# Other banks for the fourth branch's gates, and another order of VectorE's work in the token mixer

**Profiler page.** One profiled execution on the slowest core, in us unless ns is written; L12 is line 12 of the kernel. 1 busy time (PEld: TensorE's weight loads), 2 busy tenths in 40 slices (PEclk: granted clock), 3 DMA queues, 4 the chain that ended last, 5 costly groups with the idle time before them and its releaser, 6 DMA issues.

```text
span 1560.8 us, 21965 instructions
## 1 busy us (share of the span) xinstructions
PE 1486.8 (95%) x7752; PEld 1247.2 (80%) x7752; DVE 1294.0 (83%) x1826; ACT 976.5 (63%) x1237; POOL 9.0 (1%) x28
## 2 busy tenths in 40 slices
PE   7998989999999998998999999999999999999995
PEld 6886767899998976676888888888888888888884
DVE  6989885777446968966899899999999999999994
ACT  6554424534434745334788778887787887877872
POOL 0000000000000000000000000000000000000000
PEclk9999999999999999998899999999999999999997
DMA  7453344365654434444499898998988989889991
GB/s 260 148 161 108 108 135 152 120 214 189 188 182 142 150 121 135 135 135 189 173 377 362 330 360 336 353 360 336 355 351 342 352 336 362 344 346 358 356 372 54
DMA packets 106304, 385.75 MB, mean 247 GB/s; under 512 B 6272, under 2 KB 48512, under 8 KB 72448
## 3 DMA queue, kind: packets, MB, share of 16 engines
q1 hardware_dynamic: 106240, 384.92, 67.3%
HBM read 383.84 MB, written 1.05 MB: 247 GB/s over the span
## 4 chain that ended last, share of the span: by engine, by line
PE 82%; DVE 11%; ACT 2%; issue 2%; DMA 1%; SPq 0%; POOL 0%; DVEq 0%; ACTq 0%; POOLq 0%
PE bank L1604 25%; PE bank L1606 24%; PE bank L1605 24%; DVE low L1101 2%; PE bank L2062 2%; PE bank L2104 1%; ACT high L514 1%; PE bank L1791 1%; PE bank L2081 1%; DMA raw<-w_in_dram 1%; DVE ca L1176 1%; PE bank L1623 1%; PE bank L1851 1%; DVE bu L1078 1%; DVE H L1236 1%
## 5 line engine op out<-in xcount | busy, mean ns | idle before, releaser
L1604 PE MATMUL bank<-high,hT_hi 128*128 128x512 f32 (+1 forms) x1216 | 470.8, 387 | 17.2 <-DVE G L1236 8.3
L1606 PE MATMUL bank<-low,hT_hi 128*128 128x512 f32 (+1 forms) x1216 | 459.8, 378 | 0.0
L1605 PE MATMUL bank<-high,hT_lo 128*128 128x512 f32 (+1 forms) x1216 | 458.4, 377 | 0.0
L514 ACT ACTIVATE high<-raw 128x2048 fp32r<-128x2048 f32 x99 | 189.6, 1915 | 319.9 <-PE bank L1606 315.1
L1106 DVE TENSOR_TENSOR low<-raw_odd,high 128x1024 fp32r<-128x1024 f32 x264 | 317.2, 1222 | 29.4 <-ACT high L523 21.7
L1106 DVE TENSOR_TENSOR low<-raw,high 128x1024 fp32r<-128x1024 f32 x264 | 316.9, 1223 | 28.6 <-ACT high L523 20.7
L1101 DVE TENSOR_TENSOR low<-raw,high 128x2048 fp32r<-128x2048 f32 x99 | 226.6, 2289 | 118.1 <-ACT high L514 117.7
L523 ACT ACTIVATE high<-raw 128x1024 fp32r<-128x1024 f32 x264 | 279.0, 1060 | 69.5 <-PE bank L1606 47.4
L523 ACT ACTIVATE high<-raw_odd 128x1024 fp32r<-128x1024 f32 x264 | 279.3, 1060 | 67.2 <-PE bank L1606 42.8
L1604 PEld LDWEIGHTS bank<-high,hT_hi 128*128 128x128 f32 x1216 | 232.8, 191 | 63.2 <-issue 24.9
L1606 PEld LDWEIGHTS bank<-low,hT_hi 128*128 128x128 f32 x1216 | 232.0, 191 | 42.3
(11 more groups left out here) (278 smaller groups left out, 1347.6 us busy)
## 6 DMA issues: line engine op xcount, KB each, us to landing
raw<-moe_w_dram SPq DMA_DIRECT2D x132, 1024.0 KB, 6.7
raw_odd<-moe_w_dram SPq DMA_DIRECT2D x132, 1024.0 KB, 6.7
raw<-w_in_dram SPq DMA_DIRECT2D x50, 1024.0 KB, 5.2
raw<-ffn_w_dram SPq DMA_DIRECT2D x33, 1024.0 KB, 5.3
raw<-w_branch_dram SPq DMA_DIRECT2D x8, 1024.0 KB, 5.0
raw<-w_out_dram SPq DMA_DIRECT2D x8, 1024.0 KB, 5.0
X<-x_dram SPq DMA_DIRECT2D x2, 512.0 KB, 4.3
out_dram<-X SPq DMA_DIRECT2D x4, 256.0 KB, 3.2
```

What stands on the lines that cost most here:

```text
L514: act.activation(high[:, s, :], raw[:, s, :], ACT.Copy).then_inc(hi_ready[s], 1)
L1604: pe.matmul(dst, w[0], m[0], start=start, stop=False, skip_group_check=True)
L1605: pe.matmul(dst, w[1], m[0], start=False, stop=False, skip_group_check=True)
L1606: return pe.matmul(dst, w[0], m[1], start=False, stop=stop, skip_group_check=True)
```

**Starting point.**

| what | us |
|---|---|
| time, median of 3 (lowest to highest) | 1559.33 (1559.12 to 1560.92) |
| the profiled execution: its own time | 1562.6 |
| its span in the profile | 1560.8 |
| TensorE busy | 1486.8 (95%) |
| VectorE busy | 1294.0 (83%) |
| ScalarE busy | 976.5 (63%) |
| mean granted TensorE clock | 0.974 of full |

**Computes.**

```python
for i in range(DEPTH):                       # DEPTH = 2
    h = rms_norm(x, g_mix[i])
    proj = h @ w_in[i]                       # 1024 -> 2308 branch inputs and 4 x 1024 gate logits
    ...
    y_s5 = s5_ssm(u_s5, ...)                 # complex diagonal scan along the sequence
    y_s5 = jax.nn.gelu(y_s5)
    y_s5 = y_s5 * jax.nn.sigmoid(y_s5 @ s5_w_glu[i])
    y_fox = forgetting_attention(qf, kf, vf, log_f)
    y_conv = conformer_conv(conv_ab, ...)
    y_sb = stick_breaking_attention(qs, ks_, vs)
    gates = jax.nn.sigmoid(gate_logit.reshape(bsz, seq, N_BRANCH, D_MODEL))
    merged = jnp.sum(gates * jnp.einsum("blnc,ncd->blnd", ys, w_branch[i]), axis=2)
    x = x + merged @ w_out[i]
    h = rms_norm(x, g_ffn[i])
    x = x + ffn                              # swiglu, or moe_ffn in the second layer
```

**Change tried.**

- The gate logits of the fourth branch (`n` = 3, S5) go to banks 6, 7, 0, 1 in place of 0, 1, 2, 3, and so does that branch's projection. For their first half TensorE no longer waits for VectorE's `gated` of the branch before; for the second half it waits for the first half of that branch. The small product of the S5 gate (`glu`) moves from bank 6 to bank 5.
- VectorE's list in the mixer has `scan[0].first()` ahead of unit 16's split, `soft(0)` ahead of `scan[1].first()`, `scan[1].last()` ahead of unit 20's split and `apply_gates(1, 0)` ahead of `soft(1)`.
- The rows of a norm are scaled in two halves of 512 columns, each with its own signal, and TensorE's transposes start on a half. The transposes of M go by block of rows first, each behind its own wait.
- At the start the second and the third unit are each loaded one place earlier relative to the parameter and constant tables, and ScalarE computes the S5 angles of the first layer after the first two units' high parts.

```diff
         END_BANK = (7, 0, 1, 2)
+        def gate_bank(n, half, b):
+            return 2 * half + b if n < 3 else (6, 7, 0, 1)[2 * half + b]
         PROJ_BANK = (5, 1, 2, 3, 0, 1, 2, 3, 5)
...
-                    if l == 0 and j == 0:
+                    if l == 0 and j == 1:
                         sp.dma_start(PR[:, 0, N_EARLY:], params[:, N_EARLY:N_PARAM]).then_inc(params_loaded[0], 16)
-                    if l == 0 and j == 1:
+                    if l == 0 and j == 2:
                         sp.dma_start(C[:, P + 1:], consts[:, P + 1:N_STAY]).then_inc(consts_loaded, 16)
                         sp.dma_start(M[:, 0, 0:2 * P], consts[:, N_STAY:]).then_inc(masks_loaded, 16)
-                    if l == 0 and j == 2:
                         sp.dma_start(PR[:, 1, :], params[:, N_PARAM:]).then_inc(params_loaded[1], 16)
...
                 for b in range(NB):
+                    total, factor = stat[:, 4 + b:5 + b], stat[:, 6 + b:7 + b]
                     pool.wait_ge(squared, 4 * r + 2 * b + 1)
-                    step(pool.tensor_scalar(stat[:, 4 + b:5 + b], stat[:, 2 * b:2 * b + 1], D * EPS, None, ALU.add))
+                    step(pool.tensor_scalar(total, stat[:, 2 * b:2 * b + 1], D * EPS, None, ALU.add))
                     pool.wait_ge(squared, 4 * r + 2 * b + 2)
-                    total, factor = stat[:, 4 + b:5 + b], stat[:, 6 + b:7 + b]
                     step(pool.tensor_tensor(total, total, stat[:, 2 * b + 1:2 * b + 2], ALU.add))
...
                 if l == 0:
-                    s5_angles(0)
                     split_high(mix, 0)
...
                     split_small(0)
+                    s5_angles(0)
                     split_high(mix, 2)
...
                             wait_products(act, mix, 10 + 5 * n + 2 * half)
-                        act.activation(buf[:, b, half * 512:(half + 1) * 512], bank[2 * half + b][:, :], ACT.Tanh,
-                                       scale=0.5).then_inc(gate_tanh, 1)
+                        act.activation(buf[:, b, half * 512:(half + 1) * 512], bank[gate_bank(n, half, b)][:, :],
+                                       ACT.Tanh, scale=0.5).then_inc(gate_tanh, 1)
...
                         forget_soft()
-                    if u == 4:
+                    if u == 5 - l:
                         forget_tables()
...
                         act.wait_ge(glu_ready, l + 1)
-                        act.activation(cs[:, :, :], halves(bank[6]), ACT.Tanh, scale=0.25).then_inc(glu_tanh, 1)
+                        act.activation(cs[:, :, :], halves(bank[5]), ACT.Tanh, scale=0.25).then_inc(glu_tanh, 1)
                         ys_split(3, ca[:, :, :], glu_out, l + 1, 0.25)
...
                     dve.wait_ge(rms_root, 2 * r + b + 1)
-                    ts(H[:, b, :], X[:, b, :], stat[:, 6 + b:7 + b], float(D) ** 0.5, ALU.mult, ALU.mult).then_inc(normed, 1)
+                    for half in range(2):
+                        cols = slice(half * 512, (half + 1) * 512)
+                        ts(H[:, b, cols], X[:, b, cols], stat[:, 6 + b:7 + b], float(D) ** 0.5, ALU.mult,
+                           ALU.mult).then_inc(normed, 1)
...
-            dve.wait_ge(ident_loaded, 16)
             dve.wait_ge(early_loaded, 16)
...
                         if n == 0:
-                            stt(M[:, b, cols], buf[:, b, cols], 1.0, bank[2 * half + b][:, :], ALU.add,
+                            stt(M[:, b, cols], buf[:, b, cols], 1.0, bank[gate_bank(n, half, b)][:, :], ALU.add,
                                 ALU.mult).then_inc(gated, 1)
                         else:
-                            stt(buf[:, b, cols], buf[:, b, cols], 1.0, bank[2 * half + b][:, :], ALU.add,
+                            stt(buf[:, b, cols], buf[:, b, cols], 1.0, bank[gate_bank(n, half, b)][:, :], ALU.add,
                                 ALU.mult).then_inc(gated, 1)
...
                 row_max_of(3)
+                scan = [Scan(l, pair) for pair in range(ST // 2)]
                 if l == 0:
...
                 apply_gates(0, 0)
+                scan[0].first()
                 low_of(16)
...
                 row_norm(3)
-                scan = [Scan(l, pair) for pair in range(ST // 2)]
-                scan[0].first()
+                scan[0].scans()
                 low_of(17)
-                scan[0].scans()
                 scan[0].last()
                 low_of(18)
+                soft(0)
                 scan[1].first()
-                soft(0)
                 low_of(19)
...
                 scan[1].scans()
+                scan[1].last()
                 low_of(20)
-                scan[1].last()
+                apply_gates(1, 0)
                 soft(1)
-                apply_gates(1, 0)
                 low_of(21)
...
                 for b in range(NB):
-                    pe.wait_ge(normed, NB * r + b + 1)
                     for k in range(KT):
+                        if k % 4 == 0:
+                            pe.wait_ge(normed, 4 * r + 2 * b + k // 4 + 1)
                         ins = turn_tile(H, base, k, b)
...
-            def turn_merged(half):
-                for k in range(half * KT // 2, (half + 1) * KT // 2):
-                    for b in range(NB):
+            def turn_merged(l, half):
+                for b in range(NB):
+                    pe.wait_ge(merged, 12 * l + 9 + 2 * half + b)
+                    for k in range(half * KT // 2, (half + 1) * KT // 2):
                         ins = turn_tile(M, 4, k, b)
-                    if k % 2:
-                        ins.then_inc(turned, 1)
+                        if b and k % 2:
+                            ins.then_inc(turned, 1)
...
                     pe.wait_ge(gelu_out, l + 1)
-                    pe.wait_ge(a_exp, NH * l + 3)
+                    pe.wait_ge(ys_low, 4 * l + 3)
                     w = par(l, "w_glu").rearrange("p (k c) -> p k c", k=CT)
...
                         for k in range(CT):
-                            ins = pe.matmul(bank[6][:, c * SEQ:(c + 1) * SEQ], w[:, k, c * P:(c + 1) * P], g[:, k, :],
+                            ins = pe.matmul(bank[5][:, c * SEQ:(c + 1) * SEQ], w[:, k, c * P:(c + 1) * P], g[:, k, :],
                                             start=(k == 0), stop=(k == CT - 1), skip_group_check=True)
...
                     def free(_, b):
-                        if kh == 0 and n:
+                        if kh == 0 and 0 < n < 3:
                             pe.wait_ge(gated, 16 * l + 4 * (n - 1) + 2 * half + b + 1)
-                    ins, s = wide_rows(U, j, 4, 4 * kh, KT - 1, hT, lambda _, b: bank[2 * half + b][:, :],
+                        if kh == 0 and n == 3 and half:
+                            pe.wait_ge(gated, 16 * l + 8 + b + 1)
+                    ins, s = wide_rows(U, j, 4, 4 * kh, KT - 1, hT, lambda _, b: bank[gate_bank(n, half, b)][:, :],
                                        gate_ready if kh else None, free)
...
                     ys = (ys_hi[:, n % 2, :, :], ys_lo[:, n % 2, :, :])
-                    ins, s = wide_rows(U, 13 + 5 * n, CT, 0, CT - 1, ys, lambda half, b: bank[2 * half + b][:, :], branch,
-                                       lambda half, b: pe.wait_ge(gate_tanh, 16 * l + 4 * n + 2 * half + b + 1))
+                    ins, s = wide_rows(U, 13 + 5 * n, CT, 0, CT - 1, ys, lambda half, b: bank[gate_bank(n, half, b)][:, :],
+                                       branch, lambda half, b: pe.wait_ge(gate_tanh, 16 * l + 4 * n + 2 * half + b + 1))
                     ins.then_inc(used[s], 1)
...
                 for half in range(2):
-                    pe.wait_ge(merged, 12 * l + 10 + 2 * half)
-                    turn_merged(half)
+                    turn_merged(l, half)
                 for i in range(4):
```

**Outcome.** The edit saved 1.6% of the run time.

| what | before | after |
|---|---|---|
| time, median (lowest to highest), us | 1559.88 (1559.12 to 1560.92) | 1535.99 (1532.73 to 1537.58) |
| ratio, 95% interval | | 0.9839 (0.9824 to 0.9855) |
| the profiled execution: its own time, us | 1562.6 | 1532.73 |
| its span, us | 1560.8 | 1531.0 |
| mean granted TensorE clock | 0.974 | 0.986 |

The change saves 23.9 us by the medians. The two profiled executions lie 29.8 us apart, since the one of the changed kernel was its fastest.

What follows compares the result with a forecast made beforehand. The prediction took TensorE, standing still for VectorE, to set the end in the mixers. Its terms summed to 29 us saved; less a quarter, 22 us were left, giving 1537 us, range 1527 to 1551.

Steps and rivals of the forecast that it cites:

- a quarter: Taken off the 29 us sum, leaving 22, since VectorE is nearly full and part of a freed wait turns up later.
- The fourth branch's gates in other banks: In two layers' mixers, TensorE's 8.3 us wait for VectorE's third-branch apply_gates goes: about 8 us saved.
- VectorE's new order: In the mixers, TensorE's waits for the third branch's gates (7 us) and the stick-breaking sums (5 us) go.
- The early load of the third unit: At the start, ScalarE's 2.82 us wait for the third unit, now loaded ahead of tables, gives 2 us.
- The block-wise wait for M: At the transposes of M, it saves about a third of TensorE's 6.0 us wait: 2 us.
- the halved norms: Norm rows scaled in two halves, so transposes start on a half: 1 us saved.
- The clock: Behind TensorE's stops the granted clock falls; without two or three such stops about 4 us come back.
- The strongest way to the other side: In each layer, delayed splits of units 16, 19, 20 stop TensorE longer, ending near 1566 us; slower by over 0.2%: 0.05.

**Why the prediction was right, and where its steps missed.**

The prediction was 1537 us (1527 to 1551), faster; the time is 1535.99 us. The main cause of the 23.9 us saved is that in the mixers two coupled lists, VectorE's and TensorE's, lost places where one stood still for the other. With the fourth branch's gates alone put back into the old banks the kernel took 1546.53 us, which makes the banks worth 10.2 us; with VectorE's old order alone put back it took 1544.79 us, which makes the order worth 8.4; with both put back it took 1555.28 us, 18.9 for the pair. (A worth is the 23.9 us less what the run saved against the kernel before on its own chip, which took 1560.28 us here and 1561.13 us beside the runs with the old loads and with less work for VectorE.) In the first layer VectorE's idle time between unit 16 and the S5 gelu fell from 12.5 to 1.2 us while TensorE's work there moved up by 11.6 us.

The prediction began with TensorE as the engine that sets the end in the mixers, and named VectorE's full list only as a reason to take off a quarter. In the full stretch the first half of this is too simple: with 3.2 us of VectorE's work left out and TensorE's work unchanged, the kernel became faster.

Step by step:

- The fourth branch's gates in other banks were put at 8 us, the length of TensorE's waits that this removes. It measured 10.2. With the new order in place and the old banks, the first layer's wait is 9.0 us and not 6.2, VectorE loses 5.8 us behind it, and the granted clock was 0.78 over the 7 us after it. A new wait of 5.4 us at the S5 gate in the two layers is already taken off in the 10.2.
- VectorE's new order (gates ahead of the softmax, scan part in idle time, first softmax earlier) was put at 12 us by waits of 7 and 5 us. It measured 8.4. The waits did fall by 10.3 us, but TensorE runs into VectorE again at the S5 gate, for 4.4 us in the first layer, because VectorE then had almost no idle time left. The prediction said that part of a freed wait would turn up at the next, and took off a quarter; that much of its mechanism was seen.
- The early load of the third unit was put at 2 us. With the first loads and the S5 angles put back the kernel took 1537.66 us, so they are worth 0.4 us, within the noise, and 1.2 to 1.5 us at the convolution's sum in the traces. This step failed: the prediction took ScalarE's wait of 2.82 us at 19 us for time on the path, but VectorE's list sets the pace from 22 us to the convolution's end, and it ran only 0.85 us earlier.
- ScalarE's mask tables, one unit later in the first layer, were not in the sum at all, though TensorE's wait of 3.6 us for ScalarE stood in the trace of before. With them alone put back the kernel took 1537.61 us, 1.2 us more by the medians, inside the spread, and in the trace 0.5 to 2.0 us at 95 us.
- The block-wise wait for M was put at 2 us. The waits fell from 6.0 to 4.3 us, but in the second layer the granted clock behind them was 0.76 over 7 us, where it was 1.00 before, which by an estimate from these two takes up to 1.7 us back. This part was not run alone, nor were the halved norms (1 us forecast; the waits for them fell from 16.0 to 15.4 us). The parts that were put back add up to 20.5 of the 23.9 us, so 3.4 us are left for these two, GpSimd's reordered steps and the spread.
- The clock was put at 4 us. Up to the first layer's M, TensorE's listed waits fell by 8.6 us (30.9 to 22.3) and its work moved up by 15.4; in the second mixer the waits fell by 7.5 us (11.7 to 4.2) and the work moved up by 13.2. The rest, 6.8 and 5.7 us, is TensorE running its work in less time between the waits. The mean granted clock of the first 270 us rose from 0.94 to 0.99. So the clock's part was undersized, and the parts above hold it. How far is not known: the two profiled executions lie 5.9 us further apart than the medians, and part of the clock is chance.
- The strongest way to the other side, splits of units 16, 19 and 20 coming too late for TensorE, did not happen: no wait of TensorE for VectorE's split of these units is in the trace of the changed kernel.

So that the 22 us forecast lie 1.9 us from the 23.9 is in part luck, as terms missed both ways: the banks and the clock were too small, the order and the loads too large, and the tables missing. The core held better: the banks, the order and the clock together were put at 24 us, 18 after the quarter, and the two parts with the clock in them measured 18.9. That VectorE's list limits the full stretch ahead of the S5 gate was shown by leaving out 3.2 us of its work there: it came to that branch's gelu 3.1 us sooner after the cut than without it, and the kernel took 1528.79 us. That time is 5 us lower than this explains, which stays open.

The mean granted clock of the first 270 us is in this line of the kernel before (busy time by stretch: PE, PEld, DVE, ACT, POOL, granted clock, DMA share, GB/s):

```profile
0.00:270.00 270.00, 238.85 (x1285) 197.74 (x1286) 220.47 (x412) 129.91 (x180) 2.64 (x10) 0.94 0.47 153
```

and in this one of the changed kernel:

```profile
0.00:270.00 270.00, 244.87 (x1351) 202.64 (x1352) 230.37 (x435) 139.58 (x201) 4.42 (x16) 0.99 0.49 160
```

**What to carry to other kernels.**

Where two engines with long fixed lists feed each other, list both engines' idle time over the same stretch of work. A wait is not worth its length in the old trace: it depends on what else the change moves, and on whether the other engine loses time behind it. Here the banks gave 10.2 us for TensorE waits of 8.3, and the order 8.4 us for waits of 12.5. A wait in front of an engine that is ahead anyway is worth little: ScalarE's wait of 2.82 us for a load gave 0.4. Once the second engine has no idle time left, the next microsecond comes only from taking work from its list.

The Trainium skill, "Perfetto Trace Analysis", "Optimization Strategies", asks to optimize the engines that block the critical path so that the matmul engine keeps going. The traces agree: with 3.2 us taken from VectorE's list alone, TensorE's wait of 4.4 us at the S5 gate became 2.4 us.

**What the runs showed of the hardware.**

After a stop of TensorE its granted clock can fall, and the price of a wait is then more than its length. With the old banks in the changed kernel, the 7 us behind the stop of 9.0 us were (PE, PEld, DVE, ACT, POOL, granted clock, DMA share, GB/s):

```profile
206.10:213.10 7.00, 6.98 (x24) 5.47 (x24) 6.67 (x8) 0.00 (x0) 0.00 (x0) 0.78 0.22 63
```

A mean of 0.78 is a mix of the two levels, 1.2 and 2.4 GHz; 22% of 7 us is 1.5 us, the same as behind the stop of 6.2 us in the kernel before, where the granted clock was 0.78 over 7 us too. The Trainium skill tells of this in "TensorE: Matmul & The Clock Gate", "HAM oscillation — how this bites in real kernels": a kernel whose matmuls keep stopping for something else runs them again and again at half clock.

Not expected was how much of it is chance. The run with the old banks and the run with the old banks and the old order have the same program up to 92 us, and in both TensorE stops near 85 us for VectorE's part of the convolution, for 2.2 and 2.1 us. From 84 to 92 us they show

```profile
84.00:92.00 8.00, 6.28 (x21) 5.07 (x22) 7.90 (x12) 2.25 (x3) 0.00 (x0) 0.79 0.67 242
```

and

```profile
84.00:92.00 8.00, 6.37 (x28) 5.35 (x29) 7.89 (x12) 2.25 (x3) 0.00 (x0) 1.00 0.68 243
```

The first fox scores start at 95.15 us in the one and at 93.44 us in the other. In the same way a stop of 1.7 us near 124 us was followed by full clock in the changed kernel (110 to 128 us), as in the five other runs that put one of its parts, or two, back:

```profile
110.00:128.00 18.00, 16.26 (x77) 12.20 (x76) 16.85 (x35) 7.28 (x14) 0.00 (x0) 1.00 0.28 99
```

and not in the run with VectorE's shortened table, whose list up to there is the same:

```profile
110.00:128.00 18.00, 16.28 (x69) 12.15 (x69) 16.84 (x34) 7.08 (x14) 0.00 (x0) 0.91 0.27 91
```

That is 9% of 18 us, or 1.6 us, between two executions of the same work. A difference of 1 to 2 us between two profiles therefore needs a second look before a change is given the credit. The same page says in "What's actually happening" that the same kernel shows different numbers of slow matmuls from run to run, there at its start; here it is seen in the middle of one, with 77 and 69 matmuls begun in the same 18 us.
